# Expert results summed by TensorE in PSUM, and a convolution whose banks alternate by half, in a two-layer encoder on one core

**Profile.** The page is one execution under the profiler, slowest core; times in us unless marked ns, Lnnn a source line. Parts: engine busy times, 40 slices in busy tenths (PEclk is TensorE's granted clock), DMA queues, the critical chain, the costliest instruction groups (busy, mean ns, idle before and its releaser), DMA issues. The chain is left out here.

```text
span 983.5 us, 9745 instructions
## 1 busy us (share of the span) xinstructions
PE 887.7 (90%) x3848; PEld 670.0 (68%) x3848; DVE 491.3 (50%) x644; ACT 371.1 (38%) x392; POOL 102.3 (10%) x119
## 2 busy tenths in 40 slices
PE   6999999999699999999996999799699999999910
PEld 3788888877588667676753888688487676767600
DVE  4612211248846575666625626216366656565416
ACT  3223422334312346666643131121214366666420
POOL 3000000040100022121111000000000311212020
PEclk8899999979899899999998999899799999999965
DMA  9132232220317299899979132220146787999363
GB/s 319 54 125 86 85 113 100 85 86 1 128 43 285 102 332 347 313 347 388 325 295 250 55 101 72 85 86 14 72 173 255 253 320 287 392 345 342 135 175 104
DMA packets 79534, 183.80 MB, mean 187 GB/s; under 512 B 9140, under 2 KB 9200, under 8 KB 79488
## 3 DMA queue, kind: packets, MB, share of 16 engines
q1 hardware_dynamic: 67088, 155.27, 43.6%
q0 software_dynamic: 12400, 27.91, 8.9%
HBM read 176.85 MB, written 23.07 MB: 203 GB/s over the span
## 5 line engine op out<-in xcount | busy, mean ns | idle before, releaser
L1163 DVE TENSOR_TENSOR w_lo<-arena,w_hi 128x2048 fp32r<-128x2048 f32 x100 | 229.5, 2297 | 320.8 <-ACT w_hi L936 319.3
L936 ACT ACTIVATE w_hi<-arena 128x2048 fp32r<-128x2048 f32 x100 | 191.1, 1911 | 311.2 <-PE ps L474 302.6
L474 PE MATMUL ps<-w_hi,xt_hi 128*128 128x512 f32 x496 | 199.6, 402 | 9.5 <-DVE xt_lo L1645 9.5
L474 PE MATMUL ps<-w_lo,xt_hi 128*128 128x512 f32 x496 | 196.1, 395 | 0.0
L474 PE MATMUL ps<-w_hi,xt_lo 128*128 128x512 f32 x496 | 195.8, 395 | 0.0
L474 PE MATMUL ps<-xt_hi,w_hi 128*128 128x512 f32 (+1 forms) x352 | 132.6, 377 | 5.0 <-DVE arena L1627 5.0
L474 PE MATMUL ps<-xt_lo,w_hi 128*128 128x512 f32 (+1 forms) x352 | 131.6, 374 | 0.0
L474 PE MATMUL ps<-xt_hi,w_lo 128*128 128x512 f32 (+1 forms) x352 | 131.5, 374 | 0.0
L795 PE MATMUL ps<-arena,temp 128*128 128x512 f32 x256 | 115.2, 593 | 2.5 <-ACT temp L1051 2.5
L474 PEld LDWEIGHTS ps<-w_hi,xt_hi 128*128 128x128 f32 x496 | 95.1, 192 | 28.8 <-DVE xt_lo L1645 9.9
L474 PEld LDWEIGHTS ps<-w_hi,xt_lo 128*128 128x128 f32 x496 | 94.8, 191 | 20.4
(11 more groups left out here) (210 smaller groups left out, 735.6 us busy)
## 6 DMA issues: line engine op xcount, KB each, us to landing
arena<-in_moe_w_gu SPq DMA_DIRECT2D x64, 1024.0 KB, 14.3
arena<-in_moe_w_down SPq DMA_DIRECT2D x32, 1024.0 KB, 12.4
arena<-in_mlstm_w_in SPq DMA_DIRECT2D x16, 1024.0 KB, 5.6
arena<-in_conv_w_in SPq DMA_DIRECT2D x12, 1024.0 KB, 11.4
arena<-in_mlstm_w_out SPq DMA_DIRECT2D x4, 1024.0 KB, 4.9
x_of_experts<-arena SPq DMA_DIRECT2D x8, 512.0 KB, 10.0
arena<-x_of_experts SPq DMA_DIRECT2D x2, 2048.0 KB, 12.2
arena<-expert_out SPq DMA_DIRECT2D x8, 512.0 KB, 5.4
```

The costliest lines, as they stand in the source:

```text
L474: ins = pe.matmul(out, a, b, start=first and n == 0, stop=last and n == 2)
L936: act.activation(w_hi[:, parity, :], raw(slot), ACT.Copy).then_inc(s_hi, 1)
L1163: dve.tensor_tensor(w_lo[:, parity, :], raw(slot), w_hi[:, parity, :].bitcast(F32), ALU.subtract).then_inc(s_lo, 1)
```

**Old kernel.**

| | us |
|---|---|
| median of 3 runs (lowest, highest) | 987.11 (985.46, 989.29) |
| the profiled execution | 985.28 |
| its span, first to last instruction | 983.5 |
| PE busy | 887.7 |
| DVE busy | 491.3 |
| ACT busy | 371.1 |

**Reference program.**

```python
ALPHA = (2.0 * DEPTH) ** 0.25          # DEPTH = 2
for i in range(DEPTH):
    mix = _mlstm_mixer(...) if i % 2 == 0 else _shortconv_mixer(...)
    x = _layer_norm(ALPHA * x + mix, ln1_g[i], ln1_b[i])
    ffn = _grouped_moe(x, router_w, router_b, moe_w_gu[i], moe_w_down[i])
    x = _layer_norm(ALPHA * x + ffn, ln2_g[i], ln2_b[i])

def _shortconv_mixer(x, w_in, conv_w, w_out):
    b_gate, c_gate, hv = thirds of (x @ w_in)      # 1024 columns each
    u = c_gate * hv
    conv = depthwise centred width-3 convolution of u over positions
    return (b_gate * conv) @ w_out

def _grouped_moe(...):                             # 16 experts of width 256
    out = sum over the two chosen experts e of gate_e * (silu(t @ g_e) * (t @ u_e)) @ down_e
```

**Change tried.**

- **Results.** SP loads both results of each tile as plain loads, eight of 512 KB in the order of the tiles; POOL's accumulating DMA is gone. For tiles 1 to 3 PE multiplies the scaled residual and the two results by the identity into the same two banks of PSUM (`residual_in_bank`, `results_in_bank`), and the statistics and the first normalising pass read PSUM. Tile 0 is added by DVE in two steps.
- **Order after layer 0.** ACT scales the residual ahead of converting units 0 and 1 of the convolution. PE's 18 dummy matmuls become the residuals and 4 dummies; the results of tiles 1 and 2 stand ahead of the first transpose and those of tile 3 behind the second. Each tile has two banks of its own. DVE writes the low parts of tiles 0 and 1 ahead of the statistics of tile 2.
- **Convolution.** The loops over the halves of ACT and DVE are written out. Groups alternate banks over both halves (g = 0 of the second half uses banks 4 to 7), and the `unit_lo` of unit 7 comes after the products of g = 2.
- **Out-projection operands.** High and low parts of chunks 0 to 3 are written before the products of the second half, as soon as PE has finished unit 10; unit 13 is converted after chunks 4 to 7.

```diff
-        y_back = [raw(slot)[:, 0:D] for slot in (6, 7, 8, 11)]
+        y_back = [raw(slot).rearrange("p (k d) -> p k d", k=2) for slot in (6, 7, 8, 11)]
...
                 for t in range(NT):
-                    row = T + t * P
-                    sp.dma_start(y_back[t], y_dram[layer][row:row + P, :]).then_inc(s_yb[t][1], 16)
+                    for k in range(2):
+                        row = k * T + t * P
+                        sp.dma_start(y_back[t][:, k, :], y_dram[layer][row:row + P, :]).then_inc(s_yb[t][k], 16)
...
+            def summed_halves(t, source, first, last):
+                for half in range(2):
+                    ins = pe.matmul(ps[:, 2 * t + half, :], ident[:, :], source[:, half * CG:(half + 1) * CG],
+                                    start=first, stop=last)
+                return ins
+
+            def residual_in_bank(layer, t):
+
+                pe.wait_ge(s_ax, NT * layer + t + 1)
+                summed_halves(t, x_back[:, t, :], True, False)
+
+            def results_in_bank(layer, t):
+                for k in range(2):
+                    pe.wait_ge(s_yb[t][k], 16 * (layer + 1))
+                    ins = summed_halves(t, y_back[t][:, k, :], False, k == 1)
+                ins.then_inc(s_ysum, 1)
 
...
             def conv_T(t):
                 wait_x(pe, 1, t)
-                if t >= 2:
-                    pe.wait_ge(s_xtl, 16 + 2 * (t - 2) + 2)
                 for half in range(2):
                     for c in range(4):
                         f0 = (4 * half + c) * P
-                        ins = pe.transpose(ps[:, 4 + 2 * (t % 2) + half, c * P:(c + 1) * P], z[:, t, f0:f0 + P],
+                        ins = pe.transpose(ps[:, 2 * t + half, c * P:(c + 1) * P], z[:, t, f0:f0 + P],
...
             pe.wait_ge(s_cwl, 16)
             pe.transpose(ps[:, 0, 0:3 * KC], conv_rows[:, :], ident[0:3 * KC, 0:3 * KC]).then_inc(s_cwt, 1)
-            spin(18, 7)
+            pe.wait_ge(s_taps, 1)
+            pe.wait_ge(s_ye, E)
+            for t in range(1, NT):
+                residual_in_bank(0, t)
+            spin(4, 0)
+            results_in_bank(0, 1)
+            results_in_bank(0, 2)
             conv_T(0)
-            spin(1, 3)
             conv_T(1)
-            spin(4, 3)
-            pe.wait_ge(s_taps, 1)
+            results_in_bank(0, 3)
             pe.wait_ge(s_xtl, 20)
             pe.wait_ge(s_lo, SPLIT_CONV + 1)
             request_features(0, 0, range(4))
...
-                        if kh == 0 and g == 0:
-                            wait = lambda c: pe.wait_ge(s_hev, half * 8 + (c + 1))
+                        if kh == 0 and half == 1 and g < 2:
+                            wait = lambda c, g=g: pe.wait_ge(s_hev, 4 + 4 * g + (c + 1))
-                        unit_features(kh, kh, 4 * (g % 2), wait, kh == 1)
-            out_projection(1, SPLIT_CONV + 12, nothing, KC)
+                        unit_features(kh, kh, 4 * ((3 * half + g) % 2), wait, kh == 1)
+            out_projection(1, SPLIT_CONV + 12, lambda t: pe.wait_ge(s_hev, 12 + t + 1), KC)
             router(1)
             experts(1)
             late_experts(1)
+            pe.wait_ge(s_ye, 2 * E)
+            for t in range(1, NT):
+                residual_in_bank(1, t)
+            spin(4, 0)
+            for t in range(1, NT):
+                results_in_bank(1, t)
 
...
             late_experts(0)
+            scale_residual(1)
             unit_hi(SPLIT_CONV, 0, raw_count(2, 0), 0)
             unit_hi(SPLIT_CONV + 1, 1, raw_count(2, 1), 1)
-            scale_residual(1)
-            root(1, 0)
-            root(1, 1)
-            halves_hi(3, (0,))
-            root(1, 2)
-            halves_hi(3, (1,))
-            root(1, 3)
+            for t in range(NT):
+                root(1, t)
+                if t == 1:
+                    halves_hi(3, (0, 1))
             halves_hi(3, (2, 3))
 
...
+            def conv_hi(u):
+                unit_hi(SPLIT_CONV + u, u % RING2, raw_count(2, u), u % 2)
+
+            def g_hi(c):
                 act.activation(xt_hi[:, c, :], g_T[:, c, :], ACT.Copy).then_inc(s_ghx, 1)
-            for n in (14, 15):
+
+            for half in range(2):
+                conv_hi(6 * half + 2)
+                conv_hi(6 * half + 3)
+                for c in range(4):
+                    wait_bank(act, half * 3 + 10, half * 6 + (SPLIT_CONV + 1), c)
+                    act.activation(c_T[:, c, :], ps[:, 4 * half + c, :], ACT.Copy).then_inc(s_cev, 1)
+                conv_hi(6 * half + 4)
+                conv_hi(6 * half + 5)
+                conv_hi(6 * half + 6)
+                if half == 0:
+                    conv_hi(7)
+            act.wait_ge(s_hev, 12)
+            act.wait_ge(s_hl, SPLIT_CONV + 11 + HL_CREDIT)
+            for c in range(4):
+                g_hi(c)
+            act.wait_ge(s_hl, SPLIT_CONV + 12 + HL_CREDIT)
+            for c in range(4, KC):
+                act.wait_ge(s_hev, 16 + c - 3)
+                g_hi(c)
+            for n in (13, 14, 15):
                 unit_hi(SPLIT_CONV + n, n % RING2, raw_count(2, n), n % 2)
             mixer_norm(1)
             experts(1)
...
                 for half in range(2):
...
+                def first_sum():
+                    dve.wait_ge(s_yb[0][0], 16 * (layer + 1))
+                    dve.wait_ge(s_ax, NT * layer + 1)
+                    do(dve.tensor_tensor(z[:, 0, :], y_back[0][:, 0, :], x_back[:, 0, :], ALU.add))
+                    dve.wait_ge(s_yb[0][1], 16 * (layer + 1))
+                    do(dve.tensor_tensor(z[:, 0, :], y_back[0][:, 1, :], z[:, 0, :], ALU.add))
+
+                def total(t):
+                    return halves(z[:, 0, :]) if t == 0 else ps[:, 2 * t:2 * t + 2, :]
 
                 def stat(t):
-                    sum_tile(t)
+                    if t == 0:
+                        first_sum()
+                    else:
+                        dve.wait_ge(s_ysum, (NT - 1) * layer + t)
                     for hf in range(2):
-                        step_done(dve.bn_stats(stats[:, t, hf, :], z[:, t, hf * CG:(hf + 1) * CG]))
+                        step_done(dve.bn_stats(stats[:, t, hf, :], total(t)[:, hf, :]))
...
-                    do(dve.scalar_tensor_tensor(out=z[:, t, :], in0=z[:, t, :], scalar=mean_var[:, t, 0:1],
-                                                in1=ln_g[:, :], op0=ALU.subtract, op1=ALU.mult))
+                    do(dve.scalar_tensor_tensor(out=halves(z[:, t, :]), in0=total(t), scalar=mean_var[:, t, 0:1],
+                                                in1=halves(ln_g[:, :]), op0=ALU.subtract, op1=ALU.mult))
...
-                stat(2)
                 if call == 1:
                     half_lo(3, 0)
                     half_lo(3, 1)
+                stat(2)
                 stat(3)
...
-            def expert_sum(call):
-                def f(t):
-                    for k in range(2):
-                        dve.wait_ge(s_yb[t][k], 16 * (call // 2 + 1))
-                    do(dve.tensor_tensor(z[:, t, :], y_back[t], x_back[:, t, :], ALU.add))
-                return f
...
-                for g in range(3):
-                    for kh in range(2):
-                        u = 2 * g + kh + 2
-                        unit_lo(half * 6 + (SPLIT_CONV + u), u % RING2, kh)
...
-            for c in range(KC):
+            def conv_lo(u):
+                unit_lo(SPLIT_CONV + u, u % RING2, u % 2)
+
+            def g_lo(c):
                 dve.wait_ge(s_ghx, c + 1)
                 dve.tensor_tensor(xt_lo[:, c, :], g_T[:, c, :], xt_hi[:, c, :].bitcast(F32), ALU.subtract
                                   ).then_inc(s_glx, 1)
+
+            for half in range(2):
+                group = half * 3 + 10
+                for u in range(2, 6):
+                    conv_lo(6 * half + u)
+                for c in range(4):
+                    wait_bank(dve, group + 1, half * 6 + (SPLIT_CONV + 3), c)
+                    dve.wait_ge(s_cev, half * 4 + (c + 1))
+                    dve.tensor_tensor(u_T[:, c, :], ps[:, 4 * (1 - half) + c, :], c_T[:, c, :], ALU.mult
+                                      ).then_inc(s_hev, 1)
+                dve.wait_ge(s_hev, half * 8 + 8)
+                for c in range(4):
...
+                conv_lo(6 * half + 6)
+                if half == 1:
+                    for c in range(4):
+                        g_lo(c)
+                for c in range(4):
+                    wait_bank(dve, group + 2, half * 6 + (SPLIT_CONV + 5), c)
+                    dve.tensor_tensor(g_T[:, 4 * half + c, :], ps[:, 4 * half + c, :], conv_T[:, c, :], ALU.mult
+                                      ).then_inc(s_hev, 1)
+                dve.wait_ge(s_hev, half * 8 + 12)
+                if half == 0:
+                    conv_lo(7)
+            for c in range(4, KC):
+                g_lo(c)
+            conv_lo(13)
...
-            def first_results(layer):
-
-                for t in range(NT):
```

(61 more changed lines are left out.)

34 lines of the change are left out of this document (removed).

**Outcome.** Run time went down by 3.2%.

The median went from 986.97 us to 956.29 us (four runs each; 953.92 to 957.09 after). The ratio is 0.968 (95% interval 0.966 to 0.971): 30.7 us faster, where 953 was forecast. The profiled execution of the changed kernel took 955.99 us, with a span of 954.2 (983.5 before). Spans can be cut at PE rows that both kernels have, so the 29.3 us between the two profiled spans can be placed.

A forecast was written before the change was run, and what follows sets the result against it. PE was busy 90% of the span, so gains lay in its gaps and the end without PE work; 7.6 + 12.3 + 6.6 + 6.8 = 33.3 us from 985.28 gave 952.0, taken as 953, range 946 to 958 (0.70).

The forecast's parts named there:

- first rival: Small margins fail: PE's clock drops in tail and middle, g's low parts come late; about 961 us, any one 955 to 957; chance 0.16.
- (a): After layer 0's experts: plain loads and sums on PE let real PE work restart at 540.2 instead of 546.96; 6.8 us.
- (d): Tail after PE's last matmul: plain loads and sums on PE end DVE's chain earlier; 6.6 us.
- one sign of being wrong: In the sums on PE: matmul records of 0.85 us per half would show the forecast wrong.
- (b): Boundary between the convolution's halves: alternating banks remove PE's 5.2 us gap and the slow stretch behind it; 7.6 us.
- (c): Out-projection: splitting g's chunks 0 to 3 early removes PE's 9.66 us gap and slow matmuls; 12.3 us, margin 0.2 us.
- removed loops: nothing: Convolution: DVE and ACT issue the same work unrolled and have slack of several us per unit, so no gain.
- the cost of the residuals: Sums on PE, middle and tail: 1.75 us per tile's residual, from identity matmuls of 0.873 us.
- Tile 1's sum, 10.8 us after the first issue: Tail, a sign of being right: tile 1's sum in PSUM 10.8 us after the first of eight load issues (943.35 to 954.1).
- Second rival: Result loads run one after the other, 3.2 us each: middle gains -0.3, tail -3.4, about 969 us; chance 0.05.
- Third: Slower: a late load of tile 2's results ahead of the first transpose stops the convolution; 990 us or more; chance 0.03.
- fourth rival: Given back: PE waits for layer 1's expert weights, which come no sooner than their buffers; 970 to 985 us; chance 0.04.

The follow-up runs named there:

- third experiment: The kernel before with only alternating banks, unit 7's later low part and written-out loops, all of g still split at the end: 979.37 us, ratio 0.994.
- fourth experiment: The changed kernel with two more dummy matmuls ahead of the residuals, after layer 0 and in the tail: 952.57 us, ratio 0.967.
- fifth experiment: The changed kernel without the four dummy matmuls between residuals and results, in both places: 951.15 us, ratio 0.967.
- seventh: The changed kernel with dummies ahead of residuals, tile 3's first result between the first transposes, and tile 0 scaled before tile 1's sum in the tail: 950.92 us.

**Why the prediction came out as it did.**

The number alone does not decide between the forecast and its first rival: 956.29 lies in the range of 946 to 958, and also where the rival put a single failed margin (955 to 957). By the traces the forecast's gains came in all four places, and so did the rival's condition, in (a) and (d). Of the signs named, PE's gaps at the half boundary and before the out-projection are gone and DVE's wait for tile 1's sum is the longest behind its first add; but the sum was ready 12.5 us after the first issue, not 10.8, and one sign of being wrong showed: in each of the two places four records of the residuals start about 0.85 us apart, at half clock.

- **(b), 7.6 us: right.** 8.05 by the third experiment, gap and slow stretch gone together.
- **(c), 12.3 us: right in size, with a wrong margin.** 12.6 by the difference of two experiments. I counted 0.2 us between the last early low part and the end of unit 11; it was 1.75 (674.44 to 676.19). The term that was off is "removed loops: nothing": in the loop, DVE's twelve tap instructions of the second half took 9.8 us up to the next low part (673.84 to 683.63); written out they took 8.4 (661.36 to 669.73), as the 0.16 us waits between them went.
- **(a) 6.8 and (d) 6.6 us: right mechanism, mis-sized: 4.6 and 5.1.** First data and DVE's start came about as worked out. The step that failed is the cost of the residuals, 1.75 us a tile at the full clock: the clock fell, and the three took 6.92 us instead of 5.24 in both places. That was the first rival's condition, named for the tail and as a lower end for the middle. With the clock kept (fourth experiment) tail and middle take 33.72 and 30.15 us; by the forecast's own steps they were to take 33.9 (934.96 to 968.9) and 31.3 (508.89 to 540.2). So in the tail the clock is the whole miss. In the middle it also fell under the second transpose and the results of tile 3. The two falls cost 3.3 us there: 1.6 because the statistics of tile 1 start 21.1 us after the last down-projection instead of 19.5 (fourth experiment), the rest under the second fall; the forecast's other steps were 1.2 us too long. The second fall is absent from the fourth, fifth and seventh experiments, and I did not find what decides it.
- **Tile 1's sum, 10.8 us after the first issue: met with the clock kept, in part by luck.** It came after 10.7 us in the fourth and fifth experiments. But in the fifth the pair of loads was whole after 8.2 us, where 7.3 were counted; PE made up for it by adding the first result before the second had landed, which the forecast had not counted on.
- **Not foreseen:** layer 1's router took 3.2 us more, its experts 1.6 and the rest of the span 0.6 less. The router's part goes with two falls of the clock (last section), the experts' part with one that the kernel before had from 783 to 786 and the changed one has not. The 0.6 us at the end came in every kernel with the plain loads (about 7.3 us behind DVE's last pass) and in none without them (7.9), and were not followed up.
- **Second rival, loads in series: refuted.** The sixteen loads land 3.6, 7.2 and 9.8 us (least, median, most) after issue. The last of the tail, issued at 923.78, lands 9.1 us later, 13.1 after the first issue; eight in series would need 25.6. The Trainium skill (DMA: Bandwidth & Descriptors, section "Anatomy of one DMA") gives a fixed cost of about 2 us per DMA, fitted on DMAs that GpSimd issues. Paid one after the other with the bytes, that would be 12.8 us for four loads, an estimate from that section; here, on SP's loads, the fourth landed 8.2 us after the first issue (fifth experiment), so the trace does not agree with adding them up.
- **Third and fourth rival:** no late load, and no wait of PE for weights among layer 1's experts (159.70 us).

In total 33.3 us were forecast and 29.3 measured on the profiled executions: 3.7 of the difference in (a) and (d), where the clock fell, 0.8 net in the stages without an edit (-3.2 + 1.6 + 0.6 + 0.2), and 0.4 back from the convolution.

**What to carry to other kernels.**

Look for what stands ahead of the last-arriving operand on an in-order engine: here a conversion that needed PE's next stop stood ahead of the work that would have let PE go on, and one swap with other banks bought 8 us. Dummy work that is meant to keep TensorE's clock paid here where the engine would stand; between its last preparation and the data it waits for, it cost 5 us together with a slow stretch ahead of it, and nothing without one. When a sum can be moved off the vector engine, price what the vector engine does next with the time: here six adds less in each place were worth 7.7 us by stage, mostly because the tiles behind came in time.

**What the runs showed of the hardware.**

In layer 1's router PE never stands for more than 0.5 us, in the kernel before as in the changed one, and no edit touches PE's code there. Yet the changed kernel's clock fell to 0.50 in two places of that stage, and the same two in its second profile. Windows of the changed kernel, and then two of the kernel before in the same work, columns as above:

```profile
725.00:727.00 2.00, 2.00 (x7) 1.61 (x6) 0.00 (x0) 0.00 (x0) 0.00 (x0) 0.50 0.77 309
743.00:745.00 2.00, 2.00 (x4) 0.68 (x3) 0.45 (x2) 0.00 (x0) 1.70 (x2) 0.50 0.24 25
...
750.00:752.00 2.00, 2.00 (x11) 1.66 (x11) 0.00 (x0) 0.00 (x0) 0.00 (x0) 1.00 0.83 332
766.00:768.00 2.00, 2.00 (x11) 1.11 (x11) 0.93 (x4) 0.00 (x0) 1.18 (x2) 1.00 0.00 0
```

PE is shown busy for the whole of both windows of the changed kernel, so no idle time of PE in them goes with the fall. Ahead of both falls PE does the router's small matmuls, as it does in the kernel before, where the clock stayed. That kernel had a granted clock of 1.00 through the whole stage (every window of 2 us from 736 to 774), and it took 37.02 us against 40.18. Over the kernels, the count of falls sorts the times: no fall in the router's stage, 37.02 us (before); one, 38.57 to 38.63 (five kernels); two, 40.18 to 40.19 (four profiles, both of the changed kernel among them). Layer 1's experts took 159.65 to 159.71 in seven profiles without a fall and 161.28 to 161.31 in three with one. So each fall cost some 1.6 us there, and the two unforeseen rows of the first table are such falls. What decides where one comes was not tried and stays open.
